# The first four U gathers are issued ahead of the last score copies, with their V gathers behind them

### What is the reference?

```python
def peer_ffn(hn, w_peer_q, sub_keys1, sub_keys2, expert_u, expert_v):
    ...
    q = (t @ w_peer_q).reshape(T, PEER_HEADS, 2, PEER_HALF)          # 8 heads
    s1 = jnp.einsum('thd,hkd->thk', q[:, :, 0], sub_keys1)           # 128 keys
    s2 = jnp.einsum('thd,hkd->thk', q[:, :, 1], sub_keys2)
    v1, i1 = lax.top_k(s1, PEER_TOPK)                                # 16 of 128
    v2, i2 = lax.top_k(s2, PEER_TOPK)
    ...                                                              # 16 of 16 x 16 sums
    gates = jax.nn.softmax(sc, axis=-1)
    ...
        act = jax.nn.gelu(jnp.einsum('nkd,nd->nk', expert_u[e], xt), approximate=False)
        return jnp.einsum('nk,nkd->nd', g * act, expert_v[e])
```

### Which lines change?

The function that issued a U gather and its V gather is cut in two. Four U gathers of unit 0 are issued once four query chunks are made and the first unit's indices are written. GpSimd then waits for the eighth score copy as before, issues the four V gathers, and goes on in pairs from the fifth row. The waits inside the two functions, the buffers and the number of gathers are the same.

```diff
-            def gather(u, k):
+            def gather_u(u, k):
                 r = u * TOPK + k
                 if r >= RING:
                     pool.wait_ge(S("dot_ready"), r + 1 - RING)
@@
                 ).then_inc(S(f"u_row{r % RING}"), 16)
+
+            def gather_v(u, k):
+                r = u * TOPK + k
                 if r >= RING:
                     pool.wait_ge(S("row_used"), r + 1 - RING)
                 nc.gpsimd.indirect_dma_start(
@@
+            pool.wait_ge(S("pq_made"), HEADS // 2)
+            pool.wait_ge(S("uidx_ready"), 1)
+            for k in range(4):
+                gather_u(0, k)
             pool.wait_ge(S("score_ready"), HEADS)
+            for k in range(4):
+                gather_v(0, k)
             for u in range(UNITS):
                 pool.wait_ge(S("uidx_ready"), u + 1)
-                for k in range(TOPK):
-                    gather(u, k)
+                for k in range(0 if u else 4, TOPK):
+                    gather_u(u, k)
+                    gather_v(u, k)
```

### What does the profiler show before the change?

How to read it: one execution, slowest core, us unless ns; L and a number is a source line. 1 busy time by engine, 2 the same in 40 slices (tenths; PEclk the granted TensorE clock), 3 DMA queues, 4 the chain that set the end, 5 groups by cost and what they waited for, 6 DMA issues and landing times.

```text
span 1234.6 us, 12855 instructions
## 1 busy us (share of the span) xinstructions
PE 1037.1 (84%) x4168; PEld 624.6 (51%) x4168; DVE 712.0 (58%) x1582; ACT 556.5 (45%) x1335; POOL 504.0 (41%) x555
## 2 busy tenths in 40 slices
PE   5989977899989958996577778778759987999996
PEld 4767646445433313552122223223229844998995
DVE  6332324887776655585466666665567554745743
ACT  5343341777544434353354443446343622634532
POOL 1000101777777776776467777776720000000000
PEclk9998798899999999999899999998989978999998
DMA  9412301999999999999999999999931341355420
GB/s 357 176 69 68 137 17 35 398 409 409 408 409 409 409 402 409 409 409 399 404 409 409 409 409 409 409 410 409 409 114 40 123 179 68 137 205 203 162 111 35
DMA packets 106430, 345.77 MB, mean 280 GB/s; under 512 B 10128, under 2 KB 10144, under 8 KB 106240
## 3 DMA queue, kind: packets, MB, share of 16 engines
q0 software_dynamic: 73856, 268.73, 54.8%
q1 hardware_dynamic: 32512, 76.27, 16.9%
HBM read 343.92 MB, written 1.05 MB: 279 GB/s over the span
## 4 chain that ended last, share of the span: by engine, by line
PE 47%; DMA 24%; POOL 12%; DVE 6%; issue 5%; ACT 5%; SPq 0%; DVEq 0%; ACTq 0%
DMA wblk<-in_expert_u,small 22%; PE banks L1695 12%; PE banks L1924 9%; PE banks L1680 8%; PE banks L2065 8%; POOL wblk L538 6%; POOL wblk L532 6%; PE banks L1951 3%; PE banks L2022 2%; PE banks L1847 2%; DMA wblk<-in_expert_v,small 2%; DVE wblk L1335 2%; PE banks L1830 1%; PE banks L1644 1%; ACT L782 1%
## 5 line engine op out<-in xcount | busy, mean ns | idle before, releaser
L1924 PE MATMUL banks<-wblk,area 128*128 128x512 f32 x1024 | 514.4, 634 | 130.6 <-ACT area L787 120.6
L1335 DVE SCALAR_TENSOR_TENSOR wblk<-wblk,banks 128x1024 f32<-128x1024 f32 x256 | 312.2, 1219 | 235.1 <-DMA wblk<-in_expert_u,small 234.7
L1924 PEld LDWEIGHTS banks<-wblk,area 128*128 128x128 f32 x1024 | 184.0, 195 | 414.6 <-ACT area L787 251.4
L532 POOL DMA_INDIRECT wblk<-in_expert_u,small x256 | 243.5, 951 | 121.7 <-issue 64.4
L538 POOL DMA_INDIRECT wblk<-in_expert_v,small x256 | 243.2, 950 | 122.2 <-issue 62.7
L782 ACT ACTIVATE small<-small 128x1 f32<-128x1 f32 x256 | 51.5, 201 | 328.1 <-DVE wblk L1335 327.6
L787 ACT ACTIVATE area<-ident,small 128x128 f32<-128x128 f32 x256 | 102.8, 401 | 10.7 <-PE banks L1924 2.4
L2065 PE MATMUL banks<-area_r 128*128 128x256 f32 x512 | 93.7, 286 | 2.2 <-DVE area_r L1585 2.2
L1695 PE MATMUL banks<-wblk_r,area_r 128*128 128x512 f32 x384 | 87.8, 389 | 0.0
L2065 PEld LDWEIGHTS banks<-area_r 128*128 128x128 f32 x512 | 81.2, 195 | 2.8 <-DVE area_r L1585 2.6
L1695 PEld LDWEIGHTS banks<-wblk_r,area_r 128*128 128x128 f32 x384 | 71.8, 188 | 14.7
(11 more groups left out here) (298 smaller groups left out, 1290.6 us busy)
## 6 DMA issues: line engine op xcount, KB each, us to landing
wblk<-in_w_ff SPq DMA_DIRECT2D x16, 2048.0 KB, 8.4
wblk<-in_w_in SPq DMA_DIRECT2D x8, 2048.0 KB, 12.2
wblk<-in_w_out SPq DMA_DIRECT2D x4, 2048.0 KB, 7.9
wblk<-in_w_peer_q SPq DMA_DIRECT2D x4, 2048.0 KB, 16.3
wblk<-in_expert_u,small POOLq DMA_INDIRECT x256, 14.8
wblk<-in_expert_v,small POOLq DMA_INDIRECT x256, 14.7
area<-in_w_in SPq DMA_DIRECT2D x1, 3072.0 KB, 51.3
row<-in_rows SPq DMA_DIRECT2D x1, 2564.0 KB, 21.4
```

The lines of the kernel that those rows point to most:

```text
L532: nc.gpsimd.indirect_dma_start(out=uring[r % RING], out_offset=None, in_=expert_u, in_offset=bass.IndirectOffsetOnAxis(ap=uidx[:, u % 3, k ...
L1335: nc.vector.scalar_tensor_tensor(out=uring[r % RING], in0=uring[r % RING], scalar=1.0, in1=dot_banks(u // HEADS)[:, :], op0=ALU.mult, op1= ...
L1924: ins = nc.tensor.matmul(pairs[t][:, 512 * half:512 * half + 512], diag_of[t][:, r % DIAGS, :], vring[r % RING][:, 512 * half:512 * half + ...
```

### How long did it take before?

| what | value |
|---|---|
| median of 3 runs | 1239.53 us (1237.08 to 1242.7) |
| the profiled execution | 1236.48 us, span 1234.6 us |
| PE busy | 1037.1 us (84%) |
| DVE busy | 712.0 us (58%) |
| ACT busy | 556.5 us (45%) |
| POOL busy | 504.0 us (41%) |
| DMA | 345.77 MB, mean 280 GB/s |
| gathers, GpSimd | 256 of U, 243.5 us, and 256 of V, 243.2 us |

### What happened to the run time?

New time over old: 0.9969, so close to no change.

The changed kernel takes 1235.81 us (median of 20 runs, 1233.47 to 1241.26); the kernel before, run beside it, takes 1240.15 us (20 runs, 1237.08 to 1243.66). The ratio is 0.9969, with a 95% interval of 0.9958 to 0.9980: 3.8 us faster, between 2.5 and 5.2 us.

The account below looks back on a forecast made before the run. The prediction took the full DMA stream of gathers (409 GB/s) as the bound: 4.6 us of earlier start less 0 to 1.5, say 4.2 us off 1239.5, gives 1235.3 us, range 1231.5 to 1239.

Parts of the forecast that it names:

- The stream is full, so an earlier start is an earlier end: Expert gathers, 250 to near 886 us: DMA engines full at 409 GB/s, so an earlier start ends them equally earlier.
- The head start, forecast at 4.6 us: Start of the expert gathers: first U gather at about 205.6 us, fifth at about 215.8 instead of 220.44.
- The first product 3 us sooner: TensorE's first expert product, waiting for V row 0: expected near 215 us instead of 218.19.
- A loss of 0 to 1.5 us in TensorE's woven stretch: TensorE, busy throughout 250 to 280 us: GpSimd may wait more on used rows, taking 0 to 1.5 us off the gain.
- A lower clock behind the gathers: Stage behind the gathers: TensorE's granted clock 0.92 instead of 0.94, some 6.7 us longer, giving 1242 us; no separate chance given.

### Why was the prediction right, and which of its steps missed?

**The main cause.** The kernel became 3.8 us faster (0.9969, interval 0.9958 to 0.9980) because GpSimd no longer stands idle between the writing of the first expert indices and ScalarE's last score copy ("the copy" below) but issues U gathers there, and with them the whole saturated stream of gathers runs 3.9 us sooner: the fifth U gather goes 6.6 us behind the copy instead of 10.5. In the first of three traces of the changed kernel three gathers are issued ahead of the copy's end (212.41, 213.90 and 215.19 us, the copy ending at 216.03); the fourth goes 0.4 us behind it. With the four U gathers first but all of them behind the copy, the gain was gone (1240.19 us, ratio 0.9999). With the first eight gathers early and only the fifth U gather held back to 9.6 us behind the copy, 1.1 us were left (ratio 0.9991, 0.9977 to 1.0004). With two U gathers ahead the fifth went 2.8 us sooner and the trace was 2.8 us shorter from the copy to the last dot product of a U row, with which the gathers' stage ends.

**The stream is full, so an earlier start is an earlier end: right.** The prediction read this from 409 GB/s held from 250 us on while TensorE had idle time in the later stretches. Where the fifth U gather went 3.9 us sooner and the rate from 280 to 340 us stayed at 408 or 409 GB/s (three traces), the stage from the copy to the last dot product was shorter by 3.4 to 4.1 us. The stream was not quite full throughout: over slices of 31 us the rate of the kernel before was 402 GB/s near 450 us and 399 and 404 near 570 and 600 us. The first trace after the change has nearly the same there (403, 399 and 404), so there is no sign that these stretches took from the gain. "DMA: Bandwidth & Descriptors" of the Trainium skill, section "Where 436 GB/s comes from", gives 435 GB/s as the ceiling of the ports into SBUF and about 358 as the limit of the HBM side for one core, which it says binds a transfer from HBM. Here one core alone reads from HBM at a mean of 406 to 408 GB/s from 222 to 882 us in the eight traces, so the measurement decides against the second figure for this case; the first is not contradicted.

**The head start, forecast at 4.6 us: the mis-sized term; it measured 3.9 us.** The prediction let the first gather go at about 205.6 us, 0.2 us behind the end of the index write. It went 0.94 us behind it in the first trace (211.30 + 0.17 to 212.41), and 0.93 us in the second and third. Before, GpSimd had started 0.29 us behind ScalarE's score copy, and the prediction took a delay of about that size, without a reason, for a wait that VectorE ends. The rest of this sum held: the V gathers follow the four U gathers with no pause. But the head start is bounded by when GpSimd could start at all, 3.9 us ahead of where it started before, and three gathers take 4.0 us; by that estimate three would have given it, and the fourth only put V row 0 back by 1.24 us. No kernel with three was run.

**The first product 3 us sooner: wrong.** TensorE's first expert product came 8.5 us behind the copy in the first trace of the changed kernel and 8.2 and 8.1 us in the two others, against 8.3 us before. V row 0 was issued only 0.1 us sooner, counted from the copy, and stood behind four U rows: 217.67 to 224.54 is 6.9 us from its issue to the product. The prediction named both facts and still put the product 3 us forward. With two U gathers ahead, V row 0 stood behind two, and the product did come 2.9 us sooner.

**A loss of 0 to 1.5 us in TensorE's woven stretch: in the range, for a reason that was only half named.** This is the stretch in which TensorE does the second tile's work between the expert products, and the prediction expected the earlier stream to run ahead of it there. What the loss went with is TensorE's clock. TensorE idles for some 9 us ahead of its first expert product and then runs at half clock (granted 0.50, so 1.2 GHz). In the trace of the changed kernel where this lasted to 24 us behind the copy, the rate from 280 to 340 us fell to 393 GB/s and the gain was 2.5 us; where it lasted 18 and 11 us, the rate was 409 and 408 GB/s and the gain 3.4 and 3.6 us. With unused matrix products that kept TensorE busy through the idle time the clock stayed at 1.00, the rate at 409 GB/s, and that trace gained 4.1 us. The fall of the rate does not need the early start: the kernel with the four U gathers first but none early, whose first product came 12 us behind the copy and whose half clock lasted to 28 us, had it too (392 GB/s). The new order, which puts V row 0 behind four U rows, may be a part of it. With two U gathers ahead half clock lasted as long from the first product on (some 16 us), but that product came 3 us sooner and the rate stayed at 409 GB/s. That the clock causes the fall is therefore likely and not shown. "TensorE: Matmul & The Clock Gate" of the Trainium skill, section "What's actually happening", says that the two clocks are 1.2 and 2.4 GHz and that the moment of the change moves from run to run, by about half a microsecond either way. The traces agree that it moves but show more: the same kernel came back to full clock 11, 18 and 24 us behind the copy. The timings are too coarse to say what this costs on average: keeping TensorE busy gave a ratio of 0.9972 (0.9955 to 0.9988), and without it the ratio is 0.9969.

**A lower clock behind the gathers, named as the strongest way to a slower kernel: it did not happen.** The granted clock there was 0.94 before and after, and from the last dot product to the end it took 325.5 us and 326.2 us (325.5 to 326.7 us in all eight traces).

**The time.** 4.6 us less a loss of 0.4 made 4.2 us and 1235.3 us; it was 3.9 us of head start with a loss between nothing and 1.4 us, and 1235.81 us. The head start had been taken 0.7 us too long, and the 0.4 us subtracted for the loss covered a part of that. The forecast also started from 1239.5 us, the median of 3 runs, where 20 runs gave 1240.15. That it came within 0.5 us of the measured time is in part luck; that the gain is an earlier end of a full stream is not. The change of 0.31% lies within the 0.5% that had been called the likeliest outcome, with a chance of 0.80.

### What carries over to other kernels?

In front of a saturated stream of transfers, look for the earliest moment at which any of them has its address and a free buffer; what can be issued in the gap is worth its own issue time, here 1.24 us for a gather and some more for the first, up to the length of the gap. Put in that gap what needs only what is already free, let the rest keep its wait, and put in no more than fills the gap, as what stands behind it is put back. To judge a gain of this size, count both traces from one event just ahead of the change: the two spans compared outright would have called this change 4.3 us slower.

### What was not expected of the hardware?

- GpSimd started its gather 0.93 to 0.94 us behind the end of VectorE's index write in all six traces in which it stood waiting for that write, but 0.27 to 0.29 us behind the end of ScalarE's score copy in the three where it stood waiting for that. These runs don't say why. It is not VectorE's signal by itself: in the kernel before, GpSimd's small selects start 0.07 us behind the end of the VectorE write or the ScalarE copy that they wait for (84.76 to 84.83 and 90.29 to 90.36 us). The profile names a TensorE product as what ended the wait, but the four query chunks that the gather needs were made some 6 us before the indices were written.
- The time at which the same instructions upstream are reached differs between executions: the last score copy ended anywhere from 209.9 to 216.0 us in the eight traces, none of it touched by the edits. In the two traces where it ended latest (216.0 us, and 213.8 us with TensorE kept busy) the granted clock from 100 to 120 us was 0.66; in the other six it was 0.83 or 0.84.
- In the two traces in which TensorE's half clock lasted longest behind the copy (24 and 28 us, until 240.5 and 239.2 us) the DMA rate was lower 40 to 100 us later, 393 and 392 GB/s from 280 to 340 us against 408 or 409. That the queued transfers and the ring of eight rows cover TensorE's delay until then is a reading of ours and not shown.
